# Turning the softmax rows of an attention block as two products of rounded parts

## What was changed

The transposes of the normalised rows are replaced. VectorE writes the normalised rows rounded to `float32r` (`prob_hi`, in the place of `probT`, which is free until the turn), then the rest of the normalised rows after rounding (`prob_lo`, in place of `prob`). TensorE multiplies each block of both by a rounded identity (`turner`), two products that add in PSUM. The normalisation moves from slot 2, behind the split of weights there, to slot 1, right behind the maxima and ahead of that split.

```diff
+        prob_hi = at("prob_hi", [P, PCOLS], F32R, M + 26 * KB)
+        prob_lo = at("prob_lo", [P, PCOLS], F32R, M + 21 * KB)
...
+        turner = at("turner", [P, P], F32R, V + 256)
...
-                        mm = pe.transpose(aux[:, bank, c0 + (i - kb) * P:c0 + (i - kb + 1) * P],
-                                          prob[:, c:c + P], ident)
+                        dst = aux[:, bank, c0 + (i - kb) * P:c0 + (i - kb + 1) * P]
+                        pe.matmul(dst, prob_hi[:, c:c + P], turner[:], start=True, stop=False)
+                        mm = pe.matmul(dst, prob_lo[:, c:c + P], turner[:], start=False, stop=True)
...
+            chain.step(dve.tensor_copy(turner[:], ident))
...
-                if s == 2:
+                if s == 1:
 
                     dve.wait_ge(exp_done, 4 * h + 4)
                     chain.step(dve.reciprocal(rinv, rsum))
                     chain.wait()
+                    if h:
+
+                        dve.wait_ge(pv_mm, h)
                     for i in range(TT):
-                        c = prob_at[i]
-                        ins = dve.tensor_scalar(prob[:, c:c + P * (i + 1)], prob[:, c:c + P * (i + 1)],
-                                                rinv[:, i:i + 1], None, ALU.mult)
+                        part = slice(prob_at[i], prob_at[i] + P * (i + 1))
+                        chain.step(dve.tensor_scalar(prob_hi[:, part], prob[:, part], rinv[:, i:i + 1], None, ALU.mult))
+                    chain.wait()
+                    for i in range(TT):
+                        part = slice(prob_at[i], prob_at[i] + P * (i + 1))
+                        ins = dve.scalar_tensor_tensor(prob_lo[:, part], prob[:, part], rinv[:, i:i + 1],
+                                                       prob_hi[:, part].bitcast(F32), ALU.mult, ALU.subtract)
                     ins.then_inc(prob_ready, 1)
```

## The computation

```python
logits = jnp.einsum('thd,tkhd->thk', qq.astype(jnp.float32), kg) * (HEAD_DIM ** -0.5)
logits = jnp.where(valid[:, None, :], logits, -jnp.inf)
p = jax.nn.softmax(logits, axis=-1)
o = jnp.einsum('thk,tkhd->thd', p, vg)
```

## Baseline

| what | value |
|---|---|
| median of three runs | 2643.79 us |
| profiled execution | 2645.12 us, span 2643.3 us |
| TensorE busy / VectorE busy / ScalarE busy | 99% / 74% / 47% of the span |
| granted TensorE clock, mean | 0.999 of full |
| turns of all heads (L1053), 80 matmuls | 272 ns each |
| `scalar_tensor_tensor` on 128x512 (L2085) | 743 ns |
| `tensor_scalar` on 128x512 (L2270) | 508 ns |

### Profiler output for the unedited kernel

One profiled execution on the slowest core, in us unless ns is written; L12 is line 12 of the kernel. 1 busy time (PEld: TensorE's weight loads), 2 busy tenths in 40 slices (PEclk: granted clock), 3 DMA queues, 4 the chain that ended last, 5 costly groups with the idle time before them and its releaser, 6 DMA issues.

```text
span 2643.3 us, 36093 instructions
## 1 busy us (share of the span) xinstructions
PE 2623.1 (99%) x14114; PEld 2255.0 (85%) x14114; DVE 1949.0 (74%) x2293; ACT 1241.7 (47%) x1615; POOL 94.5 (4%) x116
## 2 busy tenths in 40 slices
PE   8999999999999999999999999999999999999999
PEld 6688877777888888888889999999999788888887
DVE  4565654567777775477569888888887988888887
ACT  6322344335444543234566665656655433333333
POOL 0022222100000000000000000000000000000000
PEclk9999999999999999999999999999999999999999
DMA  7589999956445557556775566566568777685753
GB/s 242 174 230 247 252 254 255 275 175 236 161 160 175 175 175 271 165 169 219 251 231 174 174 211 209 166 218 198 171 219 326 256 273 251 215 318 182 273 188 121
DMA packets 317973, 570.76 MB, mean 216 GB/s; under 512 B 20137, under 2 KB 128297, under 8 KB 317297
## 3 DMA queue, kind: packets, MB, share of 16 engines
q1 hardware_dynamic: 272688, 433.64, 49.4%
q0 software_dynamic: 20736, 58.73, 9.9%
q10 hardware_dynamic: 24384, 76.18, 7.8%
HBM read 476.05 MB, written 151.01 MB: 237 GB/s over the span
## 4 chain that ended last, share of the span: by engine, by line
PE 91%; DVE 4%; DMA 3%; issue 1%; ACT 1%; SPq 0%; ACTq 0%; DVEq 0%
PE aux L1182 8%; PE aux L1184 8%; PE aux L1183 8%; PE main L1286 7%; PE main L1288 7%; PE main L1287 7%; PE main L1182 6%; PE main L1184 6%; PE main L1183 6%; PE main L511 5%; PE main L513 5%; PE main L512 5%; PE main L1217 1%; PE aux L1217 1%; PE aux L1218 1%; PE aux L1219 1%
## 5 line engine op out<-in xcount | busy, mean ns | idle before, releaser
L1286 PE MATMUL main<-sf,f_wh 128*128 128x256 f32 x1728 | 489.3, 283 | 1.1 <-ACT keeps L1773 0.9
L1287 PE MATMUL main<-sf,f_wh 128*128 128x256 f32 x1728 | 489.0, 283 | 0.0
L1288 PE MATMUL main<-sf,f_wl 128*128 128x256 f32 x1728 | 489.0, 283 | 0.0
L1286 PEld LDWEIGHTS main<-sf,f_wh 128*128 128x128 f32 x1728 | 331.7, 192 | 1.8 <-ACT keeps L1773 1.3
L1288 PEld LDWEIGHTS main<-sf,f_wl 128*128 128x128 f32 x1728 | 331.7, 192 | 0.0
L1287 PEld LDWEIGHTS main<-sf,f_wh 128*128 128x128 f32 x1728 | 331.7, 192 | 0.0
L486 DVE TENSOR_TENSOR w_lo<-w_raw,w_hi 128x512 fp32r<-128x512 f32 (+1 forms) x184 | 123.2, 674 | 207.6 <-ACT w_hi L479 206.5
L479 ACT ACTIVATE w_hi<-w_raw 128x512 fp32r<-128x512 f32 (+1 forms) x184 | 113.1, 617 | 269.3 <-PE main L513 209.0
L511 PE MATMUL main<-act_hi,w_hi 128*128 128x512 f32 x576 | 229.9, 399 | 8.0 <-DVE w_lo L486 7.9
L1473 ACT ACTIVATE f_wh<-group 128x1024 fp32r<-128x1024 f32 x128 | 135.7, 1061 | 204.9 <-PE aux L1184 104.1
L513 PE MATMUL main<-act_hi,w_lo 128*128 128x512 f32 x576 | 225.2, 391 | 0.0
(11 more groups left out here) (311 smaller groups left out, 5887.0 us busy)
## 6 DMA issues: line engine op xcount, KB each, us to landing
group<-w_ff SPq DMA_DIRECT2D x160, 512.0 KB, 5.2
f1raw<-w_ff SPq DMA_DIRECT2D x126, 512.0 KB, 5.7
sf<-f_dram ACTq DMA_DIRECT2D x56, 1024.0 KB, 11.7
group_g<-w_in SPq DMA_DIRECT2D x100, 512.0 KB, 4.6
w_raw<-w_in SPq DMA_DIRECT2D x87, 512.0 KB, 8.2
f_dram<-piece_hi SPq DMA_DIRECT2D x112, 256.0 KB, 4.0
f_dram<-piece_lo SPq DMA_DIRECT2D x112, 256.0 KB, 5.1
t_dram<-w_o POOLq DMA_DIRECT2D x48, 512.0 KB, 8.2
```

The source lines that it names most:

```text
L1286: pe.matmul(part, hi_at(8, k)[:, cols], sh, start=first, stop=False, skip_group_check=True)
L1287: pe.matmul(part, hi_at(8, k)[:, cols], sl, start=False, stop=False, skip_group_check=True)
L1288: mm = pe.matmul(part, lo_at(8, k)[:, cols], sh, start=False, stop=last, skip_group_check=True)
```

## Expected

TensorE was taken to bound the kernel; twenty products a head at plain fp32 pace, 4.5 us in place of about 1 us, add 3.5 us a head, nearly 27 us. Forecast 2669 us, range 2647 to 2674 us.

## Timing with the edit

About level: a run takes 0.33% more time than it did.

The kernel took 2651.55 us after the change (median of seven runs, 2650.21 to 2654.12) against 2643.77 us before (seven runs): a ratio of 1.0033, 95% interval 1.0024 to 1.0043, 7.8 us slower. The profiled execution has a span of 2650.4 us against 2643.3 us, TensorE busy for 99% of it in both, at a granted clock of 1.00.

A forecast was written before the change was run, and what follows sets the result against it.

The forecast's parts named there:

- What bounds the kernel: TensorE bounds it in a head's turn: ten turns hold it 1.01 us, with no wait for VectorE in front.
- The price of a narrow rounded product: TensorE's twenty 128-column products a head: 0.06, 0.12 or 0.23 us each; the last likeliest, about one half.
- The middle case: TensorE's turn: weight load keeps distance at 0.12 us, twenty take 2.4 us, +11 us, 2655 us; ranked second likeliest.
- VectorE: Four subtractions add about 1.9 us a head; the weight split's delay, 1 to 3 us, should be hidden.
- The other side: TensorE's narrow rounded products at half price or slightly below: 2643 to 2646 us; chances: faster 0.04, within 0.2% 0.2.
- half price: On TensorE, half the columns cost half, 0.06 us a product; twenty 1.2 us, +0.2 us a head, 2645 to 2646 us.

## Review

### Why the prediction was wrong

The main cause first. TensorE bounds this stretch almost without a gap (busy for 174.84 of 175 us before), and the change gives it twenty pairs of a weight load and a product in each head in place of ten. A pair with 128 weight columns starts every 0.11 us and not faster, even with half the moving columns, so a head's turn grew from 1.01 to 2.19 us, and the way from one turn to the next by 1.15 us, 9.2 us over eight heads. About 0.6 us of it fell into waits of 0.3 us that two heads had before, which leaves 8.6 us; 7.8 us were measured, with an interval of 6.3 to 11.4 us. With the second product of each block left out, and all else of the change kept, the kernel took 2644.44 us, the time of before.

- **What bounds the kernel: right.** The turns were expected to lie on TensorE, back to back with the projection products, and the idle time ahead of them is 0.0 us after the change as well.
- **The price of a narrow rounded product: wrong, and the whole miss.** The prediction had no row for 128 moving columns of the rounded type and set three prices: 0.06, 0.12 and 0.23 us. It took the last as likeliest, the pace of plain fp32, which it summed to 27 us and 2670 us, with 2669 us as the forecast. The trace has 0.11 us, half of it. (The 0.23 us came from the duration of the products with the values, 2.32 us; the next product starts 2.07 us after them, 0.21 us for 128 columns and 25 us in all. And twenty at 0.23 us are 4.6 us a head, 29 us in all. Neither slip makes much of the miss.) The step that failed took a pace of plain fp32 for a product of the rounded type, with no row of that type behind it. With 64 weight columns and the same 128 moving columns one product started every 0.06 us, so the rounded type keeps its pace at this width.
- **The middle case came nearest, with the reason it gave.** It named the weight load as what keeps the distance, 0.12 us and 2655 us. The figure was in part luck: 0.12 us was the distance of products of 256 columns, and no row tied it to a load. Halving the moving columns and doubling the products left the distance at 0.11 us (a turn of 4.39 us); halving the weight columns brought it to 0.06 us. In the run with half the moving columns the granted clock fell in places; where it was 0.51, the distance was 0.21 us, so the price of a pair also follows the granted clock. The Trainium skill, page "TensorE: Matmul & The Clock Gate", section "LDWEIGHTS (loading the stationary operand)", states a load time in ns of about the weight columns over 1.2; an estimate from it is 107 ns for 128 columns and 53 ns for 64. At full clock the traces agree, with 0.11 us for 128 and no more than 0.06 us for 64; the 0.21 us at the fallen clock is off that formula.
- **What the rows could have told.** Products of 256 columns started every 0.12 us and those of 512 every 0.23 us: the time followed the columns, with no sign of a fall to the pace of plain fp32, and that line goes on to 0.06 us at 128 columns if nothing else holds it up. The load, which each product here has for itself, was the term that the prediction itself named for that. The row nearest in shape, the plain transposes with a load of 128 columns each, had 0.10 us a pair.
- **VectorE: right.** The four subtractions were sized at 1.9 us a head and took 1.94 us; the split behind them came 1.2 us later against TensorE's turn, and nothing waited. With the plain transposes back and all of the new VectorE work kept, the kernel took 2644.08 us against 2644.04 us.
- **The other side: its half price did not come.** At 0.06 us a product the change would have been nearly free. That distance is there only with half the weight columns, which takes twice as many products: that form, which leaves half of each block out, took 2654.58 us.

What stays open: whether at 64 weight columns the load or the 128 moving columns set the 0.06 us; both would give about that. And since a product's weight columns are also the partitions that it writes to, the runs show that the 0.11 us goes with the weight columns; that it is their load is argued, from the distance that stayed when each product wrote half as much.

### What to carry to other kernels

Where every product loads weights of its own, count the pairs and price each at the larger of two terms, one that goes with the weight columns (0.11 us for 128 in these runs, most likely the load) and one that goes with the moving columns (0.12 us for 256, 0.23 us for 512). With 128 weight columns, 128 and 64 moving columns cost the same here. A turn through a product of two rounded parts costs two loads where a plain transpose costs one, and on an engine with hardly an idle moment that doubled the price of the turn, from 1.01 to 2.19 us a head. Before a width that no row shows is priced, ask which of the two terms the rows of the next widths leave room for, and give the price that follows from them the larger chance.

### What the runs showed that was not expected

TensorE's granted clock fell in a run in which the engine, by its records, was busy without a break. In that run, made once, each product had 64 moving columns and a full load of 128 weight columns, 40 of them in a head's turn. In the third turn it had made one every 0.11 us from 464.49 us on; the clock was 1.00 up to 468 us and 0.50 in the window from 470 to 472 us, which is 1.2 GHz of 2.4. The turn's last products came every 0.21 us:

```profile
468.44 0.40 PE L1059 MATMUL aux<-turner,prob_hi 128*128 128x64 f32 x1
468.65 0.40 PE L1060 MATMUL aux<-turner,prob_lo 128*128 128x64 f32 x1
468.87 0.40 PE L1059 MATMUL aux<-turner,prob_hi 128*128 128x64 f32 x1
469.08 0.40 PE L1060 MATMUL aux<-turner,prob_lo 128*128 128x64 f32 x1
```

The granted clock from 468.4 to 469.3 us was 0.51. The mean over 405 to 620 us of that run was 0.95; an estimate from it is some 215 x 0.05 = 11 us lost to the clock, near the 9 us that the run lay above the 2669 us which 0.11 us a product would have made. Why the clock fell is not shown: behind three of the eight turns it did not. After the change itself, with products of 128 columns and turns half as long, the stretch stayed at 1.00. Also, a plain fp32 transpose of 128x128 (0.10 us) costs TensorE no more than a single rounded product of that size (0.11 us), so in this place there was nothing to win by leaving fp32: with one rounded product a block, which leaves the rest out, the kernel took 2644.44 us against 2644.04 us.
